# A decoder step on eight cores: GpSimd issues the cached keys, the cached values and the state stores at other events

**Profiler page.** The page is one execution under the profiler, slowest core; times in us unless marked ns, Lnnn a source line. Parts: engine busy times, 40 slices in busy tenths (PEclk is TensorE's granted clock), DMA queues, the critical chain, the costliest instruction groups (busy, mean ns, idle before and its releaser), DMA issues.

```text
span 550.3 us, 9960 instructions; the slowest of 8 cores (544.9 to 550.3 us)
## 1 busy us (share of the span) xinstructions
PE 531.7 (97%) x4242; PEld 510.9 (93%) x4242; DVE 211.2 (38%) x422; ACT 187.2 (34%) x325; POOL 81.2 (15%) x131
## 2 busy tenths in 40 slices
PE   7999999999999998999999997999999999999994
PEld 7999999999999998879999997997999999999994
DVE  3948943010667667412562652142201222211001
ACT  5975122131436514624643344262325000001002
POOL 0024050000221052100004550300011000000111
PEclk9799999999999998998999998999999999999998
DMA  8732282112654259903009897895089999887801
GB/s 236 237 111 72 82 139 90 29 48 79 161 131 116 74 174 276 367 14 116 2 5 308 292 236 178 241 292 167 1 243 320 336 335 295 282 250 222 252 1 42
DMA packets 29292, 94.27 MB, mean 171 GB/s; under 512 B 6200, under 2 KB 6488, under 8 KB 29248
## 3 DMA queue, kind: packets, MB, share of 16 engines
q1 hardware_dynamic: 22640, 76.00, 45.4%
q0 software_dynamic: 6608, 17.64, 12.4%
HBM read 87.73 MB, written 5.86 MB: 170 GB/s over the span
## 4 chain that ended last, share of the span: by engine, by line
PE 84%; DMA 5%; issue 4%; DVE 3%; ACT 3%; POOL 0%; SPq 0%; DVEq 0%; POOLq 0%
PE psum L406 29%; PE psum L418 23%; PE psum L359 13%; PE psum L1320 4%; DMA w_raw<-in_weights 4%; PE psum L390 2%; DMA x_raw<-in_xT 1%; PE psum L1557 1%; PE psum L1490 1%; PE psum L1100 1%; DVE w_lo L321 1%; PE psum L774 1%; PE psum L392 1%; ACT w_hi L310 1%; PE psum L795 1%
## 5 line engine op out<-in xcount | busy, mean ns | idle before, releaser
L418 PE MATMUL psum<-w_hi,x_parts 128*128 128x256 f32 x576 | 107.3, 289 | 2.5 <-DVE w_lo L321 2.5
L359 PE MATMUL psum<-x_parts,w_hi 128*128 128x384 f32 (+1 forms) x432 | 101.1, 329 | 3.0 <-DVE x_parts L497 1.6
L406 PE MATMUL psum<-gained,w_raw 128*128 128x136 f32 x832 | 97.3, 279 | 0.0
L406 PEld LDWEIGHTS psum<-gained,w_raw 128*128 128x128 f32 x832 | 96.7, 190 | 0.4 <-issue 0.4
L418 PEld LDWEIGHTS psum<-w_hi,x_parts 128*128 128x128 f32 x576 | 91.5, 196 | 3.8 <-issue 3.5
L418 PE MATMUL psum<-w_lo,x_parts 128*128 128x256 f32 x288 | 82.2, 285 | 0.0
L359 PEld LDWEIGHTS psum<-x_parts,w_hi 128*128 128x128 f32 x432 | 75.3, 193 | 4.9 <-DVE x_parts L497 2.0
L310 ACT ACTIVATE w_hi<-w_raw 128x1024 fp32r<-128x1024 f32 x44 | 45.9, 1053 | 71.7 <-DMA w_raw<-in_weights 71.6
L321 DVE TENSOR_TENSOR w_lo<-w_raw,w_hi 128x1024 fp32r<-128x1024 f32 x37 | 46.7, 1263 | 47.7 <-ACT w_hi L310 47.5
L359 PE MATMUL psum<-x_parts,w_lo 128*128 128x384 f32 (+1 forms) x192 | 62.1, 324 | 0.0
L418 PEld LDWEIGHTS psum<-w_lo,x_parts 128*128 128x128 f32 x288 | 56.5, 196 | 0.0
(11 more groups left out here) (325 smaller groups left out, 743.9 us busy)
## 6 DMA issues: line engine op xcount, KB each, us to landing
w_raw<-in_weights SPq DMA_DIRECT2D x129, 512.0 KB, 6.6
x_raw<-in_xT SPq DMA_DIRECT2D x8, 516.0 KB, 10.5
w_raw<-in_weights SPq DMA_DIRECT2D x8, 384.0 KB, 5.3
bias_far<-in_prompt_bias POOLq DMA_DIRECT2D x16, 191.8 KB, 7.2
out_kT_s<-k_T POOLq DMA_DIRECT2D x1, 2064.0 KB, 14.8
k_T<-in_win_kT POOLq DMA_DIRECT2D x1, 2048.0 KB, 12.7
v_rows<-in_win_v POOLq DMA_DIRECT2D x1, 2048.0 KB, 21.6
out_v_s<-v_rows POOLq DMA_DIRECT2D x1, 2048.0 KB, 10.6
```

Of the source, the lines that this page charges most:

```text
L359: mm = nc.tensor.matmul(PS[:, b, 0:c.stop - c.start], view(t, w, KB, P)[:, k], xhl[:, k, part, c], start=(k == 0 and w == 0 and part == 0) ...
L406: mm = nc.tensor.matmul(PS[:, b, 0:NO], w_raw[s][:, i * P:(i + 1) * P], x(k), start=(k == 0), stop=(k == last))
L418: mm = nc.tensor.matmul(PS[:, b, 0:2 * P], lhs(k, part, jb["part"]), view(t, w, 4, 2 * P)[:, i], start=(k == 0 and w == 0 and part == 0), ...
```

**Old kernel.**

| | us |
|---|---|
| median of 3 runs | 552.16 (550.46 to 553.25) |
| the profiled execution | 552.08 |
| its span on the slowest core, core 4 | 550.3 |
| spans of all cores | 544.9 to 550.3 |
| TensorE busy on core 4 | 531.7 (97%) |
| VectorE, ScalarE, GpSimd busy | 211.2, 187.2, 81.2 |

**Reference program.**

```
z = rmsnorm(x, g_mix) @ w_in                  # aq ak av | mq mk | mv | mo | gates
att = dilated window attention of 8 heads     # prompt: own keys; sample: 1024 cached keys and values + own
ml  = sigmoid(mo) * mlstm(conv+silu(mq), conv+silu(mk), mv, gates)   # 8 heads, matrix state C, vector n, max m
h = x + [rmsnorm(att) | rmsnorm(ml)] @ w_out
h = h + cross_attn(rmsnorm(h), memory K, V)   # prompt: K, V from 256 memory rows; sample: cached memory K, V
h = h + swiglu(rmsnorm(h));  y = rmsnorm(h)
```

**Modification.**

`window_load` is cut in three. The keys are issued ahead of `tails_k(2)` and `q_wide`, the sample's biases where they were, and the values after `tails_q`, with one more wait: for ScalarE's high part of the second mLSTM value tile. `states_store` moves from behind `split_low_pool` to behind the first of the three `squares_add`; its first wait is now for the last cross query instead of the gate rows. The load of the cached memory values so comes directly after `split_low_pool`.

```diff
-        def window_load(eng):
+        def window_k_load(eng):
             eng.wait_ge(own_kv_stored, 32)
             eng.wait_ge(s_ready, NP)
             eng.dma_start(akT[:, :, 0:SEQ], A["win_kT"].rearrange("j p t -> p j t")).then_inc(kc_landed, 16)
+
+        def sample_bias_load(eng):
             eng.wait_ge(l_ready, H)
...
             eng.dma_start(s_bias[0:HD, HALF:], A["sample_bias"][:, PAST:]).then_inc(sb_landed, 16)
+
+        def window_v_load(eng):
+
             eng.wait_ge(pv_ready, H)
+            eng.wait_ge(w_high, SPLIT.index(FIRST_MV + 1) + 1)
             eng.dma_start(vtok[:, :, :], A["win_v"].rearrange("(j p) c -> p j c", p=P)).then_inc(vc_landed, 16)
...
         def states_store(eng):
-            eng.wait_ge(g_rows, 1)
+            wait_taken(eng, "cq")
...
+            window_k_load(pool)
             tails_k(pool, 2)
             q_wide(pool)
-            window_load(pool)
+            sample_bias_load(pool)
             pool.dma_start(causal[:, :], A["causal"]).then_inc(causal_landed, 16)
             tails_q(pool)
+            window_v_load(pool)
             tails_k(pool, NP - 1)
             window_store(pool)
             mem_load(pool)
             cache_mem_k_load(pool)
             split_low_pool(pool, {("memk", 5): (xres_load,)})
+            cache_mem_v_load(pool)
+            squares_add(pool, "out")
             states_store(pool)
-            cache_mem_v_load(pool)
-            for kind in NORM_OF:
-                squares_add(pool, kind)
+            squares_add(pool, "co")
+            squares_add(pool, "down")
```

**Effect.** The kernel now needs 0.64% less time.

The changed kernel takes 548.81 us (median; the lowest 546.95), the kernel before 552.16 (550.09 to 553.25, seven runs each). The ratio is 0.9936, 95% interval 0.9907 to 0.9966: 3.4 us less, where 5.2 were forecast. In us the interval runs from 1.9 to 5.1 less. The profiled execution took 546.95 us.

What follows compares the result with a forecast made beforehand. TensorE, busy 97%, was the bound, so only its stops and slow stretches could give time. Core 4: 550.3 minus 3.0, 1.55 and 0.1 is 545.65, with 1.78 547.4; forecast 547.0, own range 545.3 to 548.8, overall 544.8 to 550.8.

Steps and rivals of the forecast that it cites:

- The second wait and its cause: TensorE's line-418 wait ending at 337.20 on core 4, put down to state stores slowing tile memv3: 3.0 us gone.
- Rival (a): State stores are innocent, engines slow at 326 to 334 for another reason, memv3 stays late: 551.6 us, chance 0.15.
- (b): Half a cure: memv3 lands at some 333, 1.3 us of waiting and the slow clock stay: 550.3 us, chance 0.08.
- The cost is only moved, not removed: State stores in 260-byte rows, read, modified and written by the engine, would cost as much at their new place.
- the states land slowly again: Sign of being right: at their new place the state stores land near 375 to 390, with nobody waiting.
- The surcharge for the slow clock: 48 matmuls after TensorE's wait ending at 337.20 take 7.39 us on core 4 instead of 5.84: 1.55 us won.
- the first wait: TensorE's line-418 wait for tile mv1, ending at 215.30: stays at 2.2 to 2.4 us behind the sigmoids; core 4 gains 0.1.
- The slowest of eight: Time counted is the slowest core's: core 4 summed to 545.65 us, core 5 to 545.4 before any clock gain.
- The early keys: Window keys some 17 us earlier; last mLSTM query tile lands at worst at 195.8, 3.5 us late, just hidden: zero cost.
- The later values: Window values issued at 213.9, landing at 225 to 226, at worst 235.5, before the product needing them at 241.79.
- Rival (c): Window's queue runs late, value store lands at 260.9, VectorE's causal mask 8.6 us late: 557.6 us, chance 0.06.
- 326 to 334 moves 250 GB/s or more: Sign of being right: DMA rate in the stretch that showed 43 GB/s at share 0.87 from 326 to 328.

Runs made afterwards that it cites:

- long rows: Kernel before, both state matrices stored at their old place in runs of 1040 bytes instead of 260: 548.32 us, ratio 0.9959.
- the first group: Follow-up runs on one chip, beside the kernel before at 549.95 us in the median there.
- the states' part alone: Kernel before with only the state stores moved and the cached memory values ahead of them, window transfers unmoved: 548.05 us, ratio 0.9952.
- the split ahead: Changed kernel with ScalarE's high part of tile mv1 made before the last output gate's sigmoids: 545.85 us, ratio 0.9903; again on another chip 577.71 us, 0.9887.
- the window's part alone: Changed kernel with state stores and cached memory values back in their old order and with their old wait: 549.55 us, ratio 0.9993.
- the second group: Follow-up runs on another chip with a lower granted clock, beside the kernel before at 575.05 us in the median there.
- without the states: Kernel before with the stores of C_p and C_s left out, m and tails still stored at the old place: 571.14 us, ratio 0.9932.
- The experiment that was to influence it: Changed kernel with mv1's high part before the sigmoids, plus eight extra unread matmuls among the cross values: 578.08 us, ratio 0.9882.

**Why the prediction was right or wrong.**

**The second wait and its cause: right.** It goes on all cores. Moving the stores, putting them in long rows and leaving them out all end it, and keeping them with a new window order does not. Rival (a), the innocent stores, falls with that; so does (b), since memv3 lands in 3.5 to 4.4 us and nothing is left of the wait. The Trainium skill ("DMA: Bandwidth & Descriptors", Specifications) states that transfers under 512 bytes are read, modified and written. The long rows fit that, 12 us of engine time against 52, but no trace shows the reading and modifying itself. By the Trainium skill's fit ("DMA: Bandwidth & Descriptors", the section on the anatomy of one DMA) each state would take about 2.3 us; the trace shows 3.4 and 4.1 us at the quiet place and up to 10.0 beside the weights. By that fit moving them would have been worth nothing, and the trace does not agree.

**"The cost is only moved, not removed": wrong**, and with it "the states land slowly again". That step was the prediction's own inference. In the rows shown they land in 3.4 to 6.3 us at the new place, and cost 21 us of engine time instead of 52 (one kernel, one core). Since nobody waits for them there, the sum does not feel it.

**The surcharge for the slow clock: the term that was mis-sized.** The forecast booked 1.55 us for the 48 slow matmuls behind the second wait as won for good, and took off some 0.4 us more because one or the other slow stretch might vanish. The slow stretch at 334 to 340 did vanish on every core. But on the chip of the prediction and in the first group a stretch at the lower level appeared between the cross values, on three cores after, on four with the states' part alone, on four with long rows, on seven with the split ahead; with the window's part alone, which keeps the second wait, it is on none. There 24 matmuls take 4.56 us instead of 3.03, so on these cores 1.53 us go back.

In the first group the clock gives nothing back on the whole. Its mean over all cores is 0.9873 before, 0.9876 with the states' part alone, 0.9872 with the window's part, 0.9872 with long rows and 0.9878 with the split ahead. A slow stretch less on every core would have raised it by some 0.003 (an estimate: twice the 1.55 us at half clock, in 545 us).

The times agree with that, but only one of them is sharp enough to tell. The kernel with the window's part alone waits 4.5 us per core for the low parts, 2.2 of them in the second place (means of eight cores). The kernel before was not profiled on this chip; its waits are taken to be about the same, since the states' part alone, which leaves the first wait as it was, shows 2.3 us there. Taking the second away won 1.9 us (states' part, interval 1.2 to 4.1) and 1.6 (long rows, 1.3 to 3.2), taking both away 4.1 (3.8 to 6.8). With 1.55 us of clock added, 3.8 and at least 6.0 would have been due: the interval of the long rows excludes it, the other two do not. On the chip of the prediction 3.5 us less of waiting gave 3.4 us less of time. With the surcharge at zero and core 4's waits at 3.0 and 0.1, the sum would have been 549.0; measured were 548.8. The interval there, 1.9 to 5.1 us, leaves room for most of a surcharge.

The second group does not fit. There the mean clock rises, from 0.9429 before to 0.9455 with the change and 0.9457 without the states, and the cores' mean span falls by 4.4 us, from 569.4 to 565.0, with the change. The rise would be worth some 1.5 us (an estimate: 0.0026 of 0.943, in 567 us), about what the forecast had booked. These kernels also run at 0.81 in long stretches, and which stretch the rise comes from is not shown. So the surcharge was worth about nothing on one chip and perhaps its full size on another.

**The slowest of eight.** The sum was made for core 4 and checked on core 5. Both became shorter than forecast in the profiled execution (541.5 and 542.7 us), and cores 6, 7 and 1, which carry the new slow stretch, became the last ones, at 545.0, 543.8 and 544.2. That the profiled time, 546.95, is the forecast to a tenth is chance: the other runs in the ratio took 548.6 to 548.8, and the median stands at the slow edge of the forecast's own range, 545.3 to 548.8.

**The first wait: right.** It stays, at 2.2 us, for the sigmoids stand ahead of mv1's split. That it is this order was shown by moving the split: the wait goes on all cores. That moving the split is not enough by itself was shown by two runs: with the values back at their old place the wait is there on four cores, with the keys at their old place as well on all eight. The slow stretch near 214 after this wait, left open in the prediction, was there on two cores after (3 and 4) and on three before (1, 4 and 7). So "each wait also costs something after it" holds for two cores of eight after the change, where this wait is 2.2 us on all of them.

**The early keys: right, and barely.** On core 6 the last query tile lands 11.2 us after its issue at 184.25, at 195.4, close to the worst case of 195.8; on the others it needs 8.4 to 10.6 us. TensorE's wait for a low part in line 359 is 0.4 us on core 6 and at most 1.0 (core 7); it was 0.6 on core 4 before.

**The later values: right, a little late.** On core 6 they leave at 213.6, where 213.9 was taken, and land 13.6 us later at 227.2, where 225 to 226 was forecast. The value store lands at 236.8 (237 forecast), and no wait of TensorE for the causal mask exceeds 0.4 us. VectorE's mask itself waits for TensorE, 1.6 us on every core, and for no store. Rival (c) did not come about.

**A sign that was badly chosen.** "326 to 334 moves 250 GB/s or more" did not come true: 123 GB/s on core 4 from 326 to 328, at a share of 0.31. The tile, asked for at 320.85, had landed by then:

```profile
324.00:326.00 2.00, 2.00 (x20) 2.00 (x19) 0.77 (x2) 1.56 (x3) 0.00 (x0) 1.00 0.59 147
326.00:328.00 2.00, 2.00 (x19) 2.00 (x19) 0.74 (x1) 1.97 (x3) 0.00 (x0) 1.00 0.31 123
```

(Columns: us, then busy us of TensorE's matmuls and weight loads, VectorE, ScalarE and GpSimd, granted clock, DMA share, GB/s.) A low rate beside a low share says that the engines mostly had nothing to move. The rate of the earlier trace rows, 43 GB/s at 0.87, was a finding because of the share.

**What stays open**: what makes the clock fall between the cross values. On the chip of the prediction and in the first group it falls there only in kernels without the second wait, so one would take it for the stretch at 336 come back. The second group speaks against it: in three kernels without that wait it is one core, one and none; in a kernel that keeps the wait on seven cores it is four, one of them with both slow stretches. The experiment that was to influence it did not settle it.

**What to carry to other kernels.**

Look for stretches in which the DMA engines are busy and move little, and find the transfer with short rows in flight there: move it away from the loads that somebody waits for, or lay it out in long rows; either alone is enough. Count the wait that is removed, and put the slow clock behind it into the range and not into the sum: here it came to about nothing on one chip and perhaps to its full size on another. And make the sum for every core that could become the last.

**What was not expected of the hardware.**

- The price of short rows depends on their company. 0.29 MB in 160 packets took 52 us of DMA engine time beside the weights' reads and 21 us in a quiet stretch, and 12 us in long rows beside the reads (core 4 of three kernels).
- On one chip TensorE's mean granted clock was almost independent of the waits removed (0.9872 to 0.9878 over five kernels): slow stretches that went in one place appeared in another, on some cores. On a second chip it rose from 0.9429 to 0.9455 with the same change.
- A slow stretch of some 1.5 us can stand in products that no wait precedes: near 250 it was on seven cores before and on four after.
